# Loading one late weight tile of an encoder layer in two transfers, of 120 and of 8 rows

### Which function is being tuned?

```python
D_MODEL, SEQ, D_FF = 2048, 256, 5632

def reference(x, mem, ...):
    xn = rms_norm(x, attn_norm[l])
    proj = xn @ w_in[l]                     # 2048 x 5152
    ...                                     # gated linear attention, neighbourhood attention,
    ...                                     # attention into 256 memory tokens
    x = x + jnp.concatenate([y_gla, y_na, y_mem], axis=-1) @ w_out[l]
    h = rms_norm(x, ffn_norm[l])
    gate, up = jnp.split(h @ ffn_w13[l], 2, axis=-1)
    x = x + (jax.nn.silu(gate) * up) @ ffn_w2[l]
```

### What does the change do?

Tile 170 is loaded by two transfers in place of one: its first 120 rows, with the tile's usual semaphore, and its last 8 rows, with a semaphore of their own. TensorE waits for both before the first unit of the tile. Bytes, buffers and matmuls are the same.

```diff
+RELIEVED = 170
+FIRST_ROWS = 120
...
+        rest_landed = sem("rest_landed")
...
                 if n == TILES - 1:
                     sp.dma_start(raw[slot[n]][:, 0:2], tile[:, 0:2]).then_inc(last_first, 16)
                     sp.dma_start(raw[slot[n]][:, 2:4], tile[:, 2:4]).then_inc(raw_landed[slot[n]], 16)
+                elif n == RELIEVED:
+                    sp.dma_start(raw[slot[n]][0:FIRST_ROWS], tile[0:FIRST_ROWS]).then_inc(raw_landed[slot[n]], 16)
+                    sp.dma_start(raw[slot[n]][FIRST_ROWS:P], tile[FIRST_ROWS:P]).then_inc(rest_landed, 16)
                 else:
                     sp.dma_start(raw[slot[n]], tile).then_inc(raw_landed[slot[n]], 16)
...
                     pe.wait_ge(raw_landed[slot[u // 2]], 16 * turn[u // 2])
+                if u == 2 * RELIEVED:
+                    pe.wait_ge(rest_landed, 16)
```

### What does the profiler show before the change?

One profiled execution on the slowest core, in us unless ns is written; L12 is line 12 of the kernel. 1 busy time (PEld: TensorE's weight loads), 2 busy tenths in 40 slices (PEclk: granted clock), 3 DMA queues, 4 the chain that ended last, 5 costly groups with the idle time before them and its releaser, 6 DMA issues.

```text
span 579.5 us, 5825 instructions; the slowest of 8 cores (575.5 to 579.5 us)
## 1 busy us (share of the span) xinstructions
PE 484.6 (84%) x2360; PEld 225.5 (39%) x2360; DVE 107.0 (18%) x173; ACT 130.2 (22%) x220; POOL 39.6 (7%) x51
## 2 busy tenths in 40 slices
PE   8999999989999999999966776667666767766775
PEld 4788665565566644343322222212122222222222
DVE  3778621735620111110000000000000000000000
ACT  4668443732523320021100000000000000000010
POOL 1032500301210001000000000000000000000000
PEclk9999999999999999999999999999999999899899
DMA  7999999999999999999999999999999999999993
GB/s 228 340 336 331 334 334 339 338 339 308 339 343 342 342 346 319 331 349 343 339 318 338 351 344 317 331 349 338 345 317 347 346 329 341 335 344 336 339 338 128
DMA packets 32808, 190.54 MB, mean 329 GB/s; under 512 B 3277, under 2 KB 3533, under 8 KB 12302
## 3 DMA queue, kind: packets, MB, share of 16 engines
q1 hardware_dynamic: 32702, 190.04, 97.6%
q10 hardware_dynamic: 80, 0.13, 0.1%
HBM read 189.90 MB, written 0.26 MB: 328 GB/s over the span
## 4 chain that ended last, share of the span: by engine, by line
DMA 54%; PE 43%; DVE 1%; ACT 1%; SPq 1%; issue 0%; DVEq 0%; ACTq 0%
DMA keys_gla<-wstream 23%; DMA raw<-wstream 19%; PE ps L920 15%; PE ps L913 15%; DMA A_late<-wstream 12%; PE ps L977 3%; PE ps L1151 3%; PE ps L927 2%; PE ps L933 1%; PE ps L1074 1%; PE ps L1050 1%; PE ps L1086 1%; PE ps L990 1%; DVE w_lo L718 1%; PE ps L1077 0%; PE ps L1121 0%
## 5 line engine op out<-in xcount | busy, mean ns | idle before, releaser
L920 PE MATMUL ps<-raw,x1T_s 128*64 128x512 f32 x304 | 76.7, 618 | 30.6 <-DMA raw<-wstream 30.6
L729 DVE TENSOR_TENSOR hT_s<-ps,silu_g 128x256 f32<-128x256 f32 x11 | 4.7, 424 | 308.3 <-PE ps L927 308.3
L718 DVE TENSOR_TENSOR w_lo<-raw,w_hi 128x1024 fp32r<-128x1024 f32 x38 | 49.9, 1314 | 41.4 <-ACT w_hi L492 41.4
L913 PE MATMUL ps<-w_hi,A_hi 128*128 128x512 f32 x128 | 52.5, 410 | 3.7 <-DVE w_lo L718 3.1
L913 PE MATMUL ps<-w_hi,A_lo 128*128 128x512 f32 x128 | 50.0, 391 | 0.0
L913 PE MATMUL ps<-w_lo,A_hi 128*128 128x512 f32 x128 | 50.0, 390 | 0.0
L920 PEld LDWEIGHTS ps<-raw,x1T_s 128*64 128x64 f32 x304 | 18.5, 138 | 79.5 <-DMA raw<-wstream 57.8
L492 ACT ACTIVATE w_hi<-raw 128x1024 fp32r<-128x1024 f32 x38 | 39.9, 1060 | 27.6 <-DMA raw<-wstream 15.6
L920 PE MATMUL ps<-raw,own_x 128*64 128x512 f32 x152 | 37.1, 605 | 0.0
L920 PE MATMUL ps<-raw,hT_s 128*64 128x512 f32 x104 | 24.7, 602 | 10.8 <-DMA raw<-wstream 10.7
L695 ACT ACTIVATE gate_f<-ps,stat 128x512 f32<-128x512 f32 x11 | 7.6, 687 | 115.6 <-PE ps L920 115.6
(11 more groups left out here) (198 smaller groups left out, 497.1 us busy)
## 6 DMA issues: line engine op xcount, KB each, us to landing
raw<-wstream SPq DMA_DIRECT2D x102, 1024.0 KB, 27.6
w_late<-wstream SPq DMA_DIRECT2D x21, 1024.0 KB, 19.2
A_late<-wstream SPq DMA_DIRECT2D x14, 1024.0 KB, 23.1
stage<-wstream SPq DMA_DIRECT2D x12, 1024.0 KB, 33.2
keys_gla<-wstream SPq DMA_DIRECT2D x8, 1024.0 KB, 32.3
k_e<-wstream SPq DMA_DIRECT2D x8, 1024.0 KB, 27.8
memory<-wstream SPq DMA_DIRECT2D x7, 1024.0 KB, 32.5
raw<-wstream SPq DMA_DIRECT2D x4, 512.0 KB, 19.7
```

What stands on the lines that cost most here:

```text
L718: dve.tensor_tensor(w_lo[:, i % UNIT_SLOTS], raw[slot[u // 2]][:, 2 * (u % 2):2 * (u % 2) + 2], w_hi[:, i % UNIT_SLOTS].bitcast(F32), ALU. ...
L913: mm = pe.matmul(ps[:, BANK[c] + t, :], tokens(2 * q + k, part, t), w[:, s, k, :], start=q == 0 and k == 0 and n == 0, stop=q == 7 and k = ...
L920: mm = pe.matmul(ps[k * TQ:(k + 1) * TQ, bank, :], stationary(k), raw[slot[u // 2]][:, 2 * (u % 2) + k, :], start=first, stop=last)
```

### How fast was the old version?

| what | value |
|---|---|
| time, median of 3 runs | 585.85 us (584.3 to 605.63) |
| the profiled execution's own time | 581.88 us |
| its span, slowest core (core 2) | 579.5 us |
| spans of the eight cores | 575.5 to 579.5 us (core 0: 578.1, core 6: 578.4, core 4: 575.5) |
| TensorE, matmuls busy | 484.6 us, 84% |
| moved by the 16 DMA engines | 190.54 MB, mean 329 GB/s |
| chain that ended last | DMA 54%, PE 43% |

### Faster or slower?

| | before | after |
|---|---|---|
| time, median of 7 runs | 585.85 us (582.63 to 605.63) | 588.42 us (586.99 to 590.69) |
| the profiled execution's own time | 581.88 us | 588.96 us |
| spans of the eight cores | 575.5 to 579.5 us | 581.4 to 587.1 us |

A forecast was written before the change was run, and what follows sets the result against it. The last 15 us were taken as bound by one late DMA engine on tiles 170 to 173; sparing it 64 KB gains 2.3 us on core 2, 1.7 on core 0, about 2 overall: 583.7 us, range 581.5 to 586.5.

The forecast's parts named there:

- Fifteen engines take eight rows each of the 120, and eight take one each of the rest.: Loading of tile 170: the sixteenth engine carries nothing; the eight extra rows cost eight others about 0.3 us each.
- The engine left out is the late one.: Loading of tile 170: the sixteenth engine, assumed late, is skipped and loses 64 KB, about 2.3 us.
- The late engine is 3.0 us behind at the end and could give back up to 2.3 us.: Last weight tiles: one engine trails fifteen by 3.0 us; tiles 171 to 173 land some 2.3 us earlier.
- TensorE's waits add up to 3.3 us on core 2.: Before tiles 170 and 172: waits of 2.33 and 0.96 us fall away, up to 3.3 us.
- Bytes and engine time are all that a row costs: Loading of tile 170: 64 KB less saves the late engine about 2.3 us; each extra row costs about 0.3 us.
- One more issue on SyncE is free.: Issue of tile 170's second transfer: costs nothing, since SyncE runs about 30 us ahead of the landings.
- The strongest way to slower, the late engine taking 8 KB more, ends at 586.2 us.: Loading of tile 170: the late engine takes one of the extra rows, 8 KB more instead of 64 KB less; 586.2 us.

### Why was the prediction wrong?

The forecast was 583.7 us (581.5 to 586.5), about 2 us faster; measured were 588.42 us and a ratio of 1.0082 (1.005 to 1.0114), about 4.8 us slower. Two steps of the forecast failed: that a row costs only its bytes, at a fixed time for each packet, and that the engine left out of tile 170 is the late one.

**The main cause**, which the forecast did not have: a tile that is cut by rows slows the DMA engines of a core, those that are still or already on other tiles too, for about as long as any of them works on it. In the changed kernel the rate of core 2 fell from about 340 to between 172 and 270 GB/s for 13 us, and the median 8 KB packet took 562 to 638 ns on the eight cores where it took 309. That it is the cut by rows is shown by runs in which only the loading of that tile differed. With its first 120 rows loaded alone the kernel was still slower, by a factor of 1.0075 (1.0051 to 1.01). With 64 and 64 rows, all engines in use and none relieved, it was 1.0127 (1.0086 to 1.0167), with the same dip. With a whole tile and 8 rows on top it was 1.0007 (0.9986 to 1.0028). With two blocks of HBM of the same 512 KB as in the 64 and 64 rows, but each written to all 128 partitions, it was 1.0002 (0.9979 to 1.0026), with no dip. This points to where a transfer writes: the likely reason is that engines write into the same part of SBUF at a time. That part is argued and not shown: no trace shows which partitions an engine writes, and the two-block run also changed the size of a piece and which engine reads which part of a block.

From the median engine's completion of tile 168 to that of tile 173 it takes 15.9 us before and 18.6 after (means of the cores). That is 2.7 us of the loss. The two profiled executions differ by 7.1 us (581.88 and 588.96), more than the 4.8 us of the ratio, and 1.3 us of that was there at tile 160, well ahead of the cut tile; a difference between these two traces is therefore not all due to the change.

The Trainium skill ("SBUF — State Buffer", Door 1: The DMA port swizzle) says that SBUF takes DMA through 16 ports, each for two groups of four partitions that lie 32 apart. In "DMA: Bandwidth & Descriptors" (The descriptor swizzle) it says that in a transfer of 128 partitions each engine writes to one port. The runs agree with the first: by it 64 neighbouring rows reach 8 ports of the 16, and in the run with 64 and 64 rows the packets took about twice as long (548 to 653 ns against 309). Which engine wrote which row, of 128 or of 120, no run here shows.

Step by step:

- *Fifteen engines take eight rows each of the 120, and eight take one each of the rest.* Right: 7 completion packets more. The Trainium skill ("DMA: Bandwidth & Descriptors", Why a DMA increments its semaphore by 16 and not by 1) has the rule of the largest divisor up to 16, and this count agrees.
- *The engine left out is the late one.* Wrong, and by itself enough to take the gain away. The trace has the time at which each of the 16 engines completed its share of a tile, without the engine's number. The engine that skips tile 170 shows as the first to complete tile 171. It did so at 561.3 to 564.0 us on the eight cores, 0.7 to 4.3 us ahead of the next, and on every core before the last engine had ended even tile 169 (561.8 to 569.0 us). On core 1 the late engine ended tile 169 at 568.0 us, 4.9 us behind the next, and the last completion of the 120 rows came at 571.3 us, 3.6 us behind the next: the late engine had rows in tile 170. The profile before showed that one engine was late and not which, and the forecast took the gain of 2.3 us from an engine that no row had identified.
- *The late engine is 3.0 us behind at the end and could give back up to 2.3 us.* The 3 us were read rightly from the tail of the DMA rate (on core 2 before, the last two completions of tile 173 are at 571.2 and 574.2 us), but nothing was taken off that engine. After, the last engine is 5.7 us behind the median at tile 173 (mean of the cores), before 3.4. How far engines drift apart differs between executions too (1.9 to 3.2 us in the other runs), so of these 2.3 us more the trace doesn't tell how many the cut caused.
- *TensorE's waits add up to 3.3 us on core 2.* Only the 2.33 us ahead of tile 170 were TensorE's. The 0.96 us ahead of tile 172 were idle time of the weight loads; the matmuls ran on behind them, the last 28 in 6.53 us, at the pace of the last 16 on core 0 (3.65 us). The sum went by the landing of the last tile and didn't rest on the 3.3 us.
- *Bytes and engine time are all that a row costs* (64 KB less here, 8 KB more there). This is the assumption that failed most: 8 rows loaded on top of a whole tile were indeed free within the noise (ratio 1.0007), and the 120 rows, which are 64 KB less than a tile, cost a factor of 1.0075, because the time of a packet wasn't a constant.
- *One more issue on SyncE is free.* Right: 0.58 and 1.81 us of issue, some 30 us ahead of the landings.
- *The strongest way to slower, the late engine taking 8 KB more, ends at 586.2 us.* Right in its sign for the wrong reason, and far too small: 0.3 us above the kernel before, where 4.8 were measured.

There is a second loss, in TensorE's clock. In the changed kernel TensorE of core 5, the slowest, waited 3.45 us for a tile up to 561.1 us and 2.18 us for tile 170 up to 571.4 us, and its granted clock was 0.73 in the mean from 556 to 568 us and 0.70 from 568 to 580 us, a mix of its two levels, 1.00 (2.4 GHz) and 0.50 (1.2 GHz). Its timeline and windows after, the clock third from the end:

```profile
561.12 1.68 PE L927 MATMUL ps<-raw,x1T_s 128*64 128x512 f32 x4 [3.45 <-DMA raw<-wstream]
...
571.39 1.72 PE L927 MATMUL ps<-raw,hT_s 128*64 128x512 f32 x4 [2.18 <-DMA raw<-wstream]
...
574.94 7.99 PE L927 MATMUL ps<-raw,hT_s 128*64 128x512 f32 x28
...
556.00:568.00 12.00, 8.55 (x28) 3.22 (x26) 0.00 (x0) 0.38 (x1) 0.00 (x0) 0.73 1.03 212
568.00:580.00 12.00, 9.82 (x34) 3.85 (x32) 0.42 (x1) 0.69 (x1) 0.00 (x0) 0.70 0.55 182
```

From its first matmul on tile 170 to its last of all, core 5 took 11.5 us (571.39 to 582.93); core 2 before took 8.6 us (566.81 to 575.38), at clock 1.00. So the end of core 5 was set by TensorE and no longer by the transfers: its span ends 8.6 us after its last weights landed, where it is 5.3 to 5.6 us on the other seven cores and 5.3 to 5.5 us on all cores before. That is about 3 us on core 5, and 1.2 us of the kernel's time in this execution, as the next core ended at 585.9 instead of 587.1 us. With the 120 rows alone five cores ended 6.9 to 9.4 us after their last landing, and with 64 and 64 rows three cores 8.3 to 8.4 us; both times the slowest core was among them, which is some 3 us of its span. It is not shown that the dip brings the clock down: with the tile in two halves of its columns, read in place, five cores had a clock of 0.72 or 0.86 from 568 to 580 us without a long dip, and that run was slower by 1.0034 (1.0007 to 1.0061).

No run took the clock's part out, so the split of the 4.8 us between the dip, the spread of the engines and the clock stays open. That the cut by rows causes the dip and a loss is shown.

### What carries over to other kernels?

Load SBUF tiles with transfers that span all 128 partitions, and when one has to be split, split it by columns, best with each half contiguous in HBM: here that cost nothing measurable (1.0002), halves of the columns read in place cost 0.3% (1.0034), and a split by rows cost 0.3 to 1.3%, for one tile of 174. Before unloading a late DMA engine, find out which one it is from the order of the completions, tile by tile. A transfer is not only its bytes: when the DMA share stays at 1 and GB/s falls, packets have become slower, and the transfer to blame can be one that other engines are on. And when a bound at the end is eased or moved, look also at how long TensorE takes from the last landing to the end: at a lower clock it can become the bound itself.

### What did the runs show of the hardware that was not expected?

One cut tile of 1 MB in a stream slowed its neighbours too. On core 2 of the changed kernel, the last completions of tiles 166 to 169 are at 554.1, 557.0, 561.7 and 566.2 us: the steps grew from 2.9 to 4.7 and 4.5 us before the last engine had come to tile 170 at all. After a dip the rate rises above the usual 340 GB/s: with the cut on tile 100 in place of 170 to 401 to 434 GB/s for some 6 us on core 2, and to over 420 GB/s on each of the eight cores, and then back. At 309 ns for each 8 KB, 16 engines that never wait would move 16 x 8192 B / 309 ns = 424 GB/s, and at 600 ns 218, which is about the floor of the dip. So the catching up runs at about the pace of the engines themselves, while the usual stream is held 20% below it by something that lets up after a dip; what that is stays open. It may be why a dip was cheaper in the middle of the stream (about 1.9 us lost with the cut on tile 100) than close to the end (4.8 us on tile 170).
